# Moving the first chunk's split, the sample products, two weight buffers and the last sums of a one-core decoder step

**Profile.** The page is one execution under the profiler, slowest core; times in us unless marked ns, Lnnn a source line. Parts: engine busy times, 40 slices in busy tenths (PEclk is TensorE's granted clock), DMA queues, the critical chain, the costliest instruction groups (busy, mean ns, idle before and its releaser), DMA issues.

```text
span 1440.2 us, 21521 instructions
## 1 busy us (share of the span) xinstructions
PE 1320.1 (92%) x8977; PEld 1028.1 (71%) x8977; DVE 762.1 (53%) x1252; ACT 374.4 (26%) x547; POOL 93.9 (7%) x99
## 2 busy tenths in 40 slices
PE   7989999999999999999999998999988799998772
PEld 6989899998788788799999984655543256575320
DVE  4778989898785385465674474012042122211238
ACT  3424333331111211353343462310012020111110
POOL 3840000000010100100100001000000000000000
PEclk9989999999999999999999998999999899999897
DMA  9434444444343633555654649999999999998991
GB/s 249 149 116 154 159 156 147 147 147 144 121 139 127 207 113 108 192 163 187 195 176 147 239 171 357 402 368 403 407 409 408 409 387 398 407 394 321 409 350 71
DMA packets 140534, 351.16 MB, mean 244 GB/s; under 512 B 20808, under 2 KB 21936, under 8 KB 140424
## 3 DMA queue, kind: packets, MB, share of 16 engines
q1 hardware_dynamic: 137168, 339.36, 64.8%
q0 software_dynamic: 3264, 10.37, 2.3%
HBM read 342.52 MB, written 7.18 MB: 243 GB/s over the span
## 4 chain that ended last, share of the span: by engine, by line
PE 69%; DVE 13%; DMA 11%; issue 3%; ACT 2%; SPq 1%; POOL 0%; DVEq 0%; ACTq 0%; POOLq 0%
PE bank L553 67%; DMA mslot<-in_w_exp_up 5%; DMA mslot<-in_w_exp_down 3%; DVE lo L1706 2%; DVE wA L1872 2%; DVE atok L2533 1%; SPq L1247 1%; DVE xpair L1878 1%; ACT hi L1403 1%; DVE wB L1879 1%; DMA raw<-in_w_in 1%; DMA out<-stS 1%; DVE xpair L1881 1%; DVE wA L1891 1%; DMA out<-Sf 1%
## 5 line engine op out<-in xcount | busy, mean ns | idle before, releaser
L1706 DVE TENSOR_TENSOR lo<-raw,hi 128x2048 fp32r<-128x2048 f32 x80 | 188.8, 2361 | 112.0 <-ACT hi L1403 111.5
L1403 ACT ACTIVATE hi<-raw 128x2048 fp32r<-128x2048 f32 x79 | 151.3, 1915 | 258.2 <-PE bank L553 258.2
L553 PE MATMUL bank<-XT,raw 128*128 128x264 f32 x896 | 212.5, 391 | 0.8 <-ACT GA L1500 0.8
L553 PE MATMUL bank<-XH,hi 128*128 128x264 f32 x704 | 206.2, 293 | 5.3 <-DVE lo L1706 5.2
L553 PE MATMUL bank<-XL,hi 128*128 128x264 f32 x704 | 202.0, 287 | 0.0
L553 PE MATMUL bank<-XH,lo 128*128 128x264 f32 x704 | 201.0, 285 | 0.0
L553 PEld LDWEIGHTS bank<-XT,raw 128*128 128x128 f32 x896 | 167.4, 191 | 32.0 <-issue 4.1
L553 PE MATMUL bank<-mslot,Xg 128*32 128x512 f32 (+1 forms) x1024 | 146.9, 663 | 31.5 <-DMA mslot<-in_w_exp_up 31.5
L553 PEld LDWEIGHTS bank<-XH,hi 128*128 128x128 f32 x704 | 134.5, 191 | 11.6 <-DVE lo L1706 7.2
L553 PEld LDWEIGHTS bank<-XL,hi 128*128 128x128 f32 x704 | 134.5, 191 | 0.0
L553 PEld LDWEIGHTS bank<-XH,lo 128*128 128x128 f32 x704 | 134.2, 191 | 0.0
(11 more groups left out here) (421 smaller groups left out, 2101.1 us busy)
## 6 DMA issues: line engine op xcount, KB each, us to landing
raw<-in_w_in SPq DMA_DIRECT2D x72, 1024.0 KB, 5.1
mslot<-in_w_exp_gate SPq DMA_DIRECT2D x128, 512.0 KB, 10.3
mslot<-in_w_exp_up SPq DMA_DIRECT2D x128, 512.0 KB, 12.1
mslot<-in_w_exp_down SPq DMA_DIRECT2D x60, 1024.0 KB, 14.4
raw<-in_w_out SPq DMA_DIRECT2D x16, 1024.0 KB, 5.0
mslot<-in_w_ple_gate SPq DMA_DIRECT2D x16, 1024.0 KB, 13.9
raw<-in_w_branch_b SPq DMA_DIRECT2D x8, 1024.0 KB, 5.0
raw<-in_w_branch_a SPq DMA_DIRECT2D x8, 1024.0 KB, 5.2
```

Of the source, the lines that this page charges most:

```text
L553: return nc.tensor.matmul(out, w, x, start=start, stop=stop)
L1403: nc.scalar.activation(hi[:, s % RH, :], raw[:, n % RD, :], ACT.Copy).then_inc(hi_done, 1)
L1706: v.tensor_tensor(lo[:, n % RD, :], raw[:, n % RD, :], hi[:, s % RH, :].bitcast(F32), ALU.subtract).then_inc(lo_done, 1)
```

**Starting point.**

| what | value |
|---|---|
| median of 3 runs | 1445.55 us (1442.3 to 1449.25) |
| the profiled execution's own time | 1442.14 us |
| its span | 1440.2 us |
| TensorE busy | 1320.1 us (92%) |
| VectorE busy | 762.1 us (53%) |
| ScalarE busy | 374.4 us (26%) |
| chain that ended last | PE 69%, DVE 13%, DMA 11%, issue 3%, ACT 2% |

**Computes.**

```python
z = x @ w_in                                   # 2048 x 9216, split in 7 parts
y_a, s5 = s5_mixer(u_a, s5_state, ...)         # diagonal complex recurrence
y_b, hg = hgrn2_mixer(q, f, i, g, ...)         # gated recurrence, 8 heads
merged = sigmoid(gate_a) * (y_a @ w_ba) + sigmoid(gate_b) * (y_b @ w_bb)
h = layer_norm(ALPHA * x + merged @ w_o, ln1_g, ln1_b)
moe = hierarchical_moe(h, ...)                 # top group of 4, two of its 8 experts
ple = sigmoid(h @ w_pg) * (p @ w_pp)
x_new = layer_norm(ALPHA * h + moe + ple, ln2_g, ln2_b)
```

**Patch.** x is transposed through all eight banks, and the split of chunk 0 is made in two halves after the last x copy. The S5 sample products, and the sample states that read them, go from chunk 9 to chunk 10. Two more expert buffers lie in the memory that `atok` takes later; each is used once, and `atok` is zeroed after that; the filler products now read `ML` in place of `MH`. In the last group, a product with the identity adds the old `atok` rows inside PSUM, and ScalarE copies the sums out. The 8 sample rows of the output are spread over 128 partitions for the final scaling.

```diff
@@ tensor
-            ring = [4, 5, 6, 7]
+            ring = [0, 1, 2, 3, 4, 5, 6, 7]
...
+            ring[:] = [4, 5, 6, 7]
+            for b in range(4):
+                pe.wait_ge(misc_read[b], uses[b])
...
-                if c == 9:
+                if c == 10:
                     pe.wait_ge(s_const, 16 * 3)
                     b = side("bus")
                     pe.wait_ge(ublk_ready, 1)
...
-                if c == 10:
+                if c == 11:
                     ring[:] = [6, 7]
...
-                    mm(bank[0][:, 0:NT], MH[:, i % 4, 0:128], MH[:, i % 4, :], True, True)
+                    mm(bank[0][:, 0:NT], ML[:, i % 4, 0:128], ML[:, i % 4, :], True, True)
...
+            def last_scatter(g, nb):
+                cs = slice(nb * 512, (nb + 1) * 512)
+                if nb == 0:
+                    stored(("st", 0, g))
+                banks = []
+                for tt, (t0, tn) in enumerate(TOK):
+                    banks.append(side(("sc", 0, g, nb, tt)))
+                    stored(("sc", 0, g - 1, nb, tt))
+                    mm(banks[tt][0:tn, :], ident[0:tn, 0:tn], atok[0:tn, tt, cs], True, False)
+                pe.wait_ge(out_low, 4 * g + nb + 1)
+                for tt, (t0, tn) in enumerate(TOK):
+                    mm(banks[tt][0:tn, :], SelT[:, g % 2, t0:t0 + tn], outh[:, nb % 2, :], False, False)
+                    mm(banks[tt][0:tn, :], SelT[:, g % 2, t0:t0 + tn], outl[:, nb % 2, :], False,
+                       True).then_inc(misc_ready, 1)
...
+                    down(rnd, groups - 1, lambda nb: last_scatter(groups - 1, nb))
...
+            def spread_sample_scalars(again):
+                b = side(("samples", again))
+                pe.wait_ge(f_vecs, 16 * 17)
+                pe.wait_ge(f_spread, again + 1)
+                mm(b[:, 0:2], ssel[:, :], sscal[:, :], True, True).then_inc(misc_ready, 1)
@@ buffers
+EXTRA = 2
+        [R_Z + 8192 * (q + 1) for q in range(EXTRA)])]
+        def lane(c):
+            return c if c < RM + EXTRA else (c - EXTRA) % RM
@@ sync
             for n in range(N_END):
-                if n == 3:
+                if n == 4:
                     small_inputs()
...
-                if c >= RM:
+                if c >= 2 * RM + EXTRA:
                     sp.wait_ge(m_used, c - RM + 1)
+                elif c >= RM + EXTRA:
+                    sp.wait_ge(m_used, c - RM - EXTRA + 1)
+                elif c >= RM:
+                    sp.wait_ge(chunk_used, N_END)
...
+                sp.wait_ge(f_turned, again + 1)
+                sp.dma_start(srows[:, :], atok[0:NB, 2, :]).then_inc(f_small, 16)
...
+                sp.dma_start(outs[1].rearrange("b a (c j) -> (b a c) j", c=16), syn[:, :]).then_inc(y_out, 16)
@@ gpsimd
             pool.wait_ge(flag_ready, 1)
+            pool.wait_ge(m_used, RM + EXTRA)
             for tt in range(3):
                 nc.gpsimd.memset(atok[:, tt, :], 0.0).then_inc(zeroed, 1)
...
+            for i, n in enumerate(("ln2_gain", "ln2_bias")):
+                for b in range(NB):
+                    pool.dma_start(svecs[16 * b:16 * b + 16, i, :], t[n][0].rearrange("(c j) -> c j", c=16)).then_inc(
+                        f_vecs, 16)
@@ scalar
-                if k == 7:
-                    act.wait_ge(landed[0], 16)
-                    nc.scalar.activation(hi[:, 0, :], raw[:, 0, :], ACT.Copy).then_inc(hi_done, 1)
+            act.wait_ge(landed[0], 16)
+            for half in range(2):
+                cs = slice(1024 * half, 1024 * (half + 1))
+                nc.scalar.activation(hi[:, 0, cs], raw[:, 0, cs], ACT.Copy).then_inc((hi_first, hi_done)[half], 1)
...
+            def copy_sums(g, nb):
+                for tt, (t0, tn) in enumerate(TOK):
+                    b, read = side(("sc", 0, g, nb, tt))
+                    nc.scalar.activation(atok[0:tn, tt, nb * 512:(nb + 1) * 512], b[0:tn, :],
+                                         ACT.Copy).then_inc(read, 1)
+            def last_store(g):
+                for nb in range(4):
+                    down_done(act, 0, g, nb)
...
+                    nc.scalar.activation(outh[:, nb % 2, :], bank[nb][:, :], ACT.Copy).then_inc(out_high, 1)
+                    if nb:
+                        for done in ((0, 1) if nb == 1 else (nb,)):
+                            copy_sums(g, done)
@@ vector
-                if k == 9:
-                    low(0)
+            for half in range(2):
+                cs = slice(1024 * half, 1024 * (half + 1))
+                dve.wait_ge((hi_first, hi_done)[half], 1)
+                v.tensor_tensor(lo[:, 0, cs], raw[:, 0, cs], hi[:, 0, cs].bitcast(F32),
+                                ALU.subtract).then_inc((lo_first, lo_done)[half], 1)
...
                 if c == 9:
-                    sample_states()
                     last_powers(0, (0, 1, 2))
                 if c == 10:
+                    sample_states()
+                if c == 11:
                     last_powers(1, (0,))
...
+            def last_statistics(g, nb):
+                for tt, (t0, tn) in enumerate(TOK):
+                    side_read(dve, ("sc", 0, g, nb, tt))
+                    final_link(v.bn_stats(stats[0:tn, tt, nb, :], atok[0:tn, tt, nb * 512:(nb + 1) * 512]))
...
                 store(0, g, 0)
                 store(0, g, 1)
-                scatter(0, g, 0)
-                scatter(0, g, 1)
...
+                last_statistics(g, 0)
+                last_statistics(g, 1)
                 store(0, g, 2)
+                last_statistics(g, 2)
                 store(0, g, 3)
+                last_statistics(g, 3)
+                v.memset(told, 0.0).then_inc(f_turned, 1)
...
+                final_link(v.tensor_copy(sscal[:, 0:1], mv[0:NB, 2, 0:1]))
+                v.tensor_copy(sscal[:, 1:2], rstd[0:NB, 2:3]).then_inc(f_spread, 1)
...
-                for tt, (t0, tn) in enumerate(TOK):
+                for tt, (t0, tn) in enumerate(TOK[0:2]):
...
+                b, read = side(("samples", again))
+                v.tensor_copy(sums2[:, :], b[:, 0:2]).then_inc(read, 1)
+                dve.wait_ge(f_small, 16 * again + 16)
+                dve.wait_ge(f_vecs, 16 * 17)
+                side_read(dve, ("samples", again))
+                v.scalar_tensor_tensor(out=syn[:, :], in0=srows[:, :], scalar=sums2[:, 0:1], in1=svecs[:, 0, :],
+                                       op0=ALU.subtract, op1=ALU.mult).then_inc(gained, 1)
+                dve.wait_ge(gained, 5 * again + 5)
+                v.scalar_tensor_tensor(out=syn[:, :], in0=syn[:, :], scalar=sums2[:, 1:2], in1=svecs[:, 1, :],
+                                       op0=ALU.mult, op1=ALU.add).then_inc(f_out, 1)
```

More of the change, by code:

```diff
@@ L58 @@
 C_MASK = 400
-C_END = C_MASK + 8 * 128
+C_SEL = C_MASK + 8 * 128
+C_END = C_SEL + 128
 def shape_constants():
@@ L72, in shape_constants @@
     c[:, C_MASK:C_MASK + 128] = np.eye(128)
+    c[0:NB, C_SEL:C_SEL + 128] = r[None, :] // 16 == np.arange(NB)[:, None]
     for n, w in enumerate(LEVELS):
@@ L251, in build @@
     mslot = [at(f"mslot{n}", off, [P, 2048]) for n, off in enumerate(
-        [R_GAB + 8192 * q for q in range(4)] + [R_RAW + 8192 * q for q in range(4)] + [R_HI, R_HI + 8192])]
+        [R_GAB + 8192 * q for q in range(4)] + [R_RAW + 8192 * q for q in range(4)] + [R_HI, R_HI + 8192] +
+        [R_Z + 8192 * (q + 1) for q in range(EXTRA)])]
     gsil = at("gsil", masks_at, [P, FE])
@@ L264, in build @@
     logT = at("logT", R_Z + 40960, [36, NT])
+    srows = at("srows", R_AR + 50272, [P, 128])
+    syn = at("syn", R_AR + 50272 + 512, [P, 128])
+    svecs = at("svecs", R_AR + 50272 + 1024, [P, 2, 128])
+    ssel = at("ssel", R_AR + 49216, [NB, 128])
+    sums2 = at("sums2", R_AR + 49216 + 544, [P, 2])
+    sscal = at("sscal", R_AR + 49216 + 512, [NB, 2])
     wrb = at("wrb", R_AR + 43264, [P, KD, 36])
@@ L331, in build @@
         landed = [sem(f"chunk_landed{s}") for s in range(RD)]
-        m_land = [sem(f"expert_chunk_landed{n}") for n in range(RM)]
+        m_land = [sem(f"expert_chunk_landed{n}") for n in range(RM + EXTRA)]
         hi_done, lo_done, chunk_used = sem("high_done"), sem("low_done"), sem("chunk_used")
@@ L339, in build @@
         misc_ready = sem("side_bank_ready")
-        misc_read = {b: sem(f"side_bank{b}_read") for b in (4, 5, 6, 7)}
+        misc_read = {b: sem(f"side_bank{b}_read") for b in range(8)}
+        hi_first, lo_first = sem("first_chunk_half_high"), sem("first_chunk_half_low")
         chain = sem("vector_chain")
@@ L368, in build @@
         gained = sem("gained")
+        f_spread, f_turned, f_small = sem("sample_scalars_ready"), sem("sample_rows_spread"), sem("sample_rows_stored")
+        f_vecs = sem("spread_gain_and_bias_loaded")
         norm_act = sem("normalized")
@@ L441, in build @@
         misc = {}
-        uses = {4: 0, 5: 0, 6: 0, 7: 0}
+        uses = {b: 0 for b in range(8)}
         first_group = [sum(len(p) for p in PLANS[:rnd]) for rnd in range(len(PLANS))]
@@ L489, in build @@
```

(72 more changed lines are left out.)

**After the run.** Run time went down by 1.0%.

| | before | changed | ratio, 95% interval |
|---|---|---|---|
| first comparison, medians | 1444.32 us | 1428.41 us | 0.9895 (0.9873 to 0.9918) |
| both kernels on another chip, medians | 1443.58 us | 1430.86 us | 0.9914 (0.9894 to 0.9933) |
| profiled execution, span | 1440.2 us | 1425.0 us | |

What follows compares the result with a forecast made beforehand. Bounds: dense stages by matrix products with VectorE close behind, expert stage from 870 us by weight transfers, end by VectorE. 7.5 - 1.9 + 5.1 + 6.0 = 16.7 us off 1445.55 gives 1429 us, range 1421 to 1438 us.

Steps and rivals of the forecast that it cites:

- The gap at chunk 9: Sample products one chunk later: most of 8.6 us (4.97 us wait, some 3.6 us low clock) goes, say 7.5 us.
- The rival: Chunks 9 to 40: VectorE, not TensorE, paces them and absorbs the shift; part of the about 1450 us case (slower: 0.02).
- The start: First chunk's halves behind all sixteen x copies: first product at about 22.9 us instead of 21.04, 1.9 us lost.
- The expert buffers: Expert stage: two more 1 MB chunks fetched in idle transfer time put the stream ahead by 5.1 us.
- The end: Kernel's end: sample-row operations replaced by small ones, about 4 us, and identity products, about 2 us; 6.0 us won.
- the identity products fill TensorE's idle time: Last group: additions move from VectorE to ScalarE copies that overlap the statistics, about 2 us won.
- The other half of that step: Final scaling: four sample-row operations, 2.46 us twice, leave VectorE's chain for small ones, about 4 us won.

Runs made afterwards that it cites:

- the kernel with the old last sums: Changed kernel with the last group's additions back on VectorE, without identity products and ScalarE's copies of the sums: 1426.19 us, ratio 0.9896; again on another chip 1427.69 us.

**Why the prediction was right, and where one of its steps failed.**

The forecast was 1429 us, between 1421 and 1438; the changed kernel took 1428.41 us against 1444.32 us, ratio 0.9895 (0.9873 to 0.9918), and on a second chip 1430.86 against 1443.58 us. The main cause is a gap of TensorE ahead of the S5 sample products at weight chunk 9, with a stretch at a lower granted clock behind it, which went when the products were moved to the next chunk: with that move alone the kernel took 1435.06 us beside 1443.0 us (ratio 0.9953, 0.9933 to 0.9974), and the weight splits from chunk 13 to 43 came 7.9 us earlier (7.1 us of it behind weight chunk 2, the rest ahead of the edit). Two once-used expert buffers are the second cause: alone they gave 1436.98 us beside 1443.0 us (ratio 0.9957, 0.9938 to 0.9976).

**The gap at chunk 9, put at 7.5 us: right, a little more.** TensorE had waited 4.97 us for VectorE's spread of the sample inputs, whose last operation ends at 87.50 us; the products begin at 87.70 us. Rows of the kernel before:

```profile
82.98 1.99 DVE L1828 TENSOR_TENSOR ublk<-U,small 128x64 f32<-128x64 f32 x1
...
85.16 2.34 DVE L1828 TENSOR_TENSOR ublk<-U,small 128x64 f32<-128x64 f32 x1
```

```profile
80.87 4.02 POOL L1314 TENSOR_TENSOR Pi<-Pi,Pr 128x1024 f32<-128x1024 f32 x1
...
85.03 2.39 POOL L1316 TENSOR_TENSOR Pi<-ptmp,Pi 128x1024 f32<-128x1024 f32 x1
```

The spread is four equal operations. Two take 0.21 us; the other two take 1.99 and 2.34 us, and each of them ends within 0.1 us of a GpSimd table product that runs beside it. This reads as VectorE held up by GpSimd for most of the spread's 4.5 us, and so for most of the gap. The prediction does not mention it, and it is not shown: no run took the GpSimd products away from there. The following window, 90 to 100 us, was granted 0.59 of the clock in the mean, so most of it stood at 1.2 of the two levels 1.2 and 2.4 GHz, and held 54 products; after the change it is 1.00 with 88 in one execution and 0.83 with 74 in another. From ScalarE's copy of weight chunk 2 to that of chunk 13 the time fell from 84.47 to 75.71 us, so 8.8 us, and it took 75.84 us in that other execution too. The rival, that VectorE paces these chunks and the gap only moves, held for a small part only. With the move alone TensorE waited 2.10 us for a weight split behind VectorE's table work, and the gain from chunk 2 to 13 was 7.1 us; with the whole change it waited 0.4 us at that place in one execution and 0.6 us in another, with VectorE 9.93 of 10 us busy from 90 to 100 us.

**The start, put at 1.9 us lost: right up to where it can be followed.** The split of the first weight chunk now stands behind all copies of x, and the first product starts at 23.14 us in place of 21.04. (The forecast wrote 22.9 us; its terms, 19 us, a copy of 1.91 us and half of a subtraction of 2.71 us, add up to 22.3 us.) ScalarE's copy of weight chunk 2 starts at 31.5 us in the mean of four executions with the new start and at 29.6 us in four with the old one. With the old start put back, the splits of chunks 13 and 43 came 1.84 and 1.87 us earlier. That kernel's time, 1430.15 us, does not show it, since the recurrence stage of one and the same program took 280.65 us in one execution and 284.45 us in another.

**The expert buffers, put at 5.1 us: right within a wide spread.** The idle time that they used is that from 840 to 860 us, as the stage begins: 159 GB/s before and 263 GB/s with the buffers alone, which is the two chunks. From 860 to 870 us, the window that the forecast named, the transfer engines were 0.26 busy before and 0.16 busy with the buffers alone. From the last dense chunk to the last down products the time fell by 6.2 us in the first pair of profiles and by 4.2 us with the buffers alone. Over all profiles it was 562.4 to 567.5 us with them (six) and 566.6 and 568.8 us without: 3 us less in the mean, with ranges that overlap. The medians, 1436.98 beside 1443.0 us with the buffers alone, put the share at 6 us; it is known to some 2 or 3 us only.

**The end, put at 6 us won: wrong in the step that the identity products fill TensorE's idle time.** That step was to give 2 us and cost 4. From the last group's first down products to the first scaling of output rows the kernel before needs 23.99 us and the changed one 28.03; with only these products and ScalarE's copies undone it is 24.13 us, and the median on one chip 1427.69 in place of 1430.86 us. An identity product for one token tile stands as two instructions in the trace, and three of them take 2.93 us for a block of 512 columns, 11.7 us for four blocks (2.93, 2.87, 2.93, 2.93). The idle time of TensorE that they could fill was 1.67, 1.69 and 1.52 us, together 4.9 us, as rows of the kernel before show:

```profile
1396.71 3.64 PE L553 MATMUL bank<-mslot,hidT 128*32 128x512 f32 x32
1402.02 0.47 PE L553 MATMUL bank<-outh,SelT 128*128 128x512 f32 x1 [1.67 <-issue]
...
1408.86 0.50 PE L553 MATMUL bank<-outh,SelT 128*128 128x512 f32 x1 [1.69 <-DVE outl L2541]
...
1413.89 0.50 PE L553 MATMUL bank<-outh,SelT 128*128 128x512 f32 x1 [1.52 <-DVE outl L2541]
```

What is over lies between down products that could have started: up to the last scatter the end became 6.1 us longer (23.3 us in place of 17.2). ScalarE's copies were undone together with the products; that the products cost the time is read from the chain that ended last, which TensorE alone fills from 1380.28 to 1406.02 us. Taking the additions off VectorE gives some of it back at the last block: from the last scatter to the first scaling 4.7 us (1405.26 to 1409.97) against 6.8 us before (1413.89 to 1420.70).

The identity products have float32 operands and take 2.93 / 3 = 0.98 us for 512 columns. The scatter products beside them, of the same shape but with operands that the program declares as the reduced float32 type (`fp32r`), start every 0.23 us, a quarter of that. The Trainium skill, "FP8 and Floating Point Precision", section "TensorE Precision Notes", says that true float32 takes four passes through the array; the trace agrees, with 0.98 against 0.23 us. The forecast had put no duration on these products, and that was the omission.

The other half of that step held. Four row operations on 8 partitions, 4.9 us, became two of 0.35 us on 128, and the time from the first scaling to the end fell from 19.50 to 15.03 us, 4.5 us where about 4 were forecast.

**Why the total still fitted.** The end gave 0.4 us (4.47 less 4.04) in place of 6. The forecast was 16.7 us off 1445.55, and the first pair of spans differs by 15.2 us. That starting median of three runs was itself high: 16 later runs of the kernel before have the median 1443.0 us, from which a gain of 16.7 us would have ended at 1426.3 us. Chunk 9 gave 1.3 us more than forecast, the experts 1.1 us more in that pair, and the recurrence stage 1.9 us that no part of the change was expected to bring and that lies within its spread between executions. The second chip's 12.7 us is nearer to what the parts say without that luck.

**What to carry to other kernels.**

Before idle time of an engine is filled with products, put a duration on each from a row of the same type and width, and compare the sum with the idle time of that stretch: 11.7 us did not fit into 4.9 us, and what stands between two products that the end needs is on the path. A wait of TensorE is worth more than its length where the window behind it shows a lower granted clock, and moving the waiting products one step later can remove most of both. Look also at why the data came late: here two of four small operations took about ten times as long as the other two, beside GpSimd's products. In a stage paced by transfers, look for idle transfer engines ahead of it and for memory that is not needed until later. When a change moves a stage in time, compare windows at the same place of the stage and not at the same time of the span.

**What the runs showed that was not expected.**

VectorE's subtraction for a weight split, two tiles of on-chip memory in and one out, takes 2.28 us alone and 2.7 to 4.5 us beside GpSimd's table products. In the kernel with the sample products moved alone, the split of chunk 10 fell on GpSimd's last ones, as the timeline shows:

```profile
82.37 1.98 POOL L1314 TENSOR_TENSOR Pi<-Pi,Pr 128x1024 f32<-128x1024 f32 x1
84.49 2.45 POOL L1316 TENSOR_TENSOR Pi<-ptmp,Pi 128x1024 f32<-128x1024 f32 x1
```

```profile
84.62 4.48 DVE L1706 TENSOR_TENSOR lo<-raw,hi 128x2048 fp32r<-128x2048 f32 x1
```

In the whole change the same split starts at 89.37 us, with GpSimd done, and takes 2.28 us. The Trainium skill, "SBUF — State Buffer", section "Who interferes with whom", says that a VectorE instruction with two inputs in SBUF contends with a GpSimd instruction that reads it; the trace agrees, 4.48 against 2.28 us.

One program's stages differ between executions more than expected: 280.65 and 284.45 us for the recurrence stage, 567.5 and 565.2 us for the expert stage, in two profiles of the kernel with the old last sums. An effect of 2 us in such a stage is read from stretches that don't depend on transfers, or not at all.
